# Two expert routers rebuilt around raw rows, token-major logits and Max8, with 47 matmuls on constant tiles beside them

**Profiler page.** How to read it: one execution, slowest core, us unless ns; L and a number is a source line. 1 busy time by engine, 2 the same in 40 slices (tenths; PEclk the granted TensorE clock), 3 DMA queues, 4 the chain that set the end, 5 groups by cost and what they waited for, 6 DMA issues and landing times.

```text
span 1050.8 us, 12256 instructions
## 1 busy us (share of the span) xinstructions
PE 915.4 (87%) x4545; PEld 492.6 (47%) x4545; DVE 300.2 (29%) x644; ACT 198.2 (19%) x428; POOL 36.1 (3%) x68
## 2 busy tenths in 40 slices
PE   6998979999999986999995999987778888877786
PEld 4676548555555553766543533333223333333232
DVE  3355345233333324204204312201111111111113
ACT  3232322212222112113411211101011101011002
POOL 4000320000000000000002000000000000000000
PEclk9999989999999999899997999999999999999998
DMA  9940441789999999843325599999999999999994
GB/s 322 352 155 1 168 173 46 320 361 421 423 422 422 423 420 398 312 153 113 119 101 212 202 404 420 421 422 422 422 422 422 422 422 422 422 422 422 422 421 179
DMA packets 61121, 340.08 MB, mean 324 GB/s; under 512 B 10300, under 2 KB 11344, under 8 KB 23840
## 3 DMA queue, kind: packets, MB, share of 16 engines
q1 hardware_dynamic: 55536, 337.60, 79.7%
q10 hardware_dynamic: 5136, 1.87, 0.7%
q0 software_dynamic: 416, 0.16, 0.1%
HBM read 338.56 MB, written 1.05 MB: 323 GB/s over the span
## 4 chain that ended last, share of the span: by engine, by line
PE 54%; DMA 37%; DVE 5%; ACT 2%; issue 1%; SPq 1%; DVEq 0%; ACTq 0%
DMA ring<-in_expert_w_up_dram 29%; PE ps L790 17%; PE ps L1663 8%; DMA ring<-in_w_up_dram 7%; PE ps L839 6%; PE ps L1806 5%; PE ps L1865 4%; PE ps L858 3%; PE ps L770 2%; PE ps L1653 1%; PE ps L1841 1%; ACT xs L1084 1%; PE ps L1045 1%; PE ps L1779 1%; PE ps L811 1%
## 5 line engine op out<-in xcount | busy, mean ns | idle before, releaser
L790 PE MATMUL ps<-ring,work 128*64 128x256 f32 (+1 forms) x2048 | 346.1, 488 | 73.1 <-DMA ring<-in_expert_w_gate_dram 31.7
L790 PEld LDWEIGHTS ps<-ring,work 128*64 128x64 f32 x2048 | 157.1, 137 | 265.5 <-issue 237.1
L839 PE MATMUL ps<-ring,work 128*64 128x512 f32 x744 | 170.6, 598 | 0.7 <-ACT work L614 0.7
L692 DVE TENSOR_TENSOR work<-work,ps 128x256 f32<-128x256 f32 (+1 forms) x32 | 17.8, 555 | 328.7 <-PE ps L790 328.7
L839 PEld LDWEIGHTS ps<-ring,work 128*64 128x64 f32 x744 | 52.6, 136 | 96.6 <-issue 95.4
L1663 PE MATMUL ps<-xT,ring 128*128 128x256 f32 (+1 forms) x384 | 89.7, 394 | 1.3 <-issue 1.3
L1663 PEld LDWEIGHTS ps<-xT,ring 128*128 128x128 f32 x384 | 75.3, 198 | 13.9 <-issue 2.4
L858 PE MATMUL ps<-parts 128*128 128x512 f32 x256 | 75.8, 418 | 1.6 <-DVE parts L713 1.6
L614 ACT ACTIVATE work<-ps 128x256 f32<-128x256 f32 (+1 forms) x32 | 15.7, 491 | 241.9 <-PE ps L819 241.9
L622 ACT ACTIVATE work<-ps,small 128x512 f32<-128x512 f32 x32 | 22.0, 687 | 199.2 <-PE ps L839 199.2
L1806 PE MATMUL ps<-ring,work 128*128 128x512 f32 x128 | 56.0, 595 | 2.1 <-ACT work L1334 1.7
(11 more groups left out here) (320 smaller groups left out, 623.7 us busy)
## 6 DMA issues: line engine op xcount, KB each, us to landing
ring<-in_expert_w_gate_dram SPq DMA_DIRECT2D x64, 1024.0 KB, 23.4
ring<-in_expert_w_up_dram SPq DMA_DIRECT2D x64, 1024.0 KB, 23.6
ring<-in_expert_w_down_dram SPq DMA_DIRECT2D x61, 1024.0 KB, 23.6
ring<-in_w_gate_dram SPq DMA_DIRECT2D x32, 1024.0 KB, 15.2
ring<-in_w_up_dram SPq DMA_DIRECT2D x32, 1024.0 KB, 16.9
ring<-in_w_down_dram SPq DMA_DIRECT2D x32, 1024.0 KB, 15.8
ring<-in_w_in_dram SPq DMA_DIRECT2D x18, 1024.0 KB, 15.8
ring<-in_w_out_dram SPq DMA_DIRECT2D x8, 1024.0 KB, 11.0
```

Source lines behind the costliest of these rows:

```text
L790: mm = pe.matmul(ps[CAP * e:CAP * e + CAP, 4 + which, 0:ff], slots, chunks[e][:, k, :], start=(k0 + k == 0), stop=(k0 + k == KC - 1), skip ...
L839: mm = pe.matmul(ps[CAP * e:CAP * e + CAP, 6 + half, :], hT[:, c0 + k, CAP * e:CAP * e + CAP], chunks[e][:, k, 512 * half:512 * half + 512 ...
```

**Timings so far.**

| what | us |
|---|---|
| median of 3 runs (1047.26 to 1051.18) | 1051.07 |
| the profiled execution's own time | 1052.49 |
| its span | 1050.8 |
| busy: TensorE / VectorE / ScalarE / GpSimd | 915.4 / 300.2 / 198.2 / 36.1 |
| mean granted clock of TensorE | 0.976 |
| GpSimd's split for the second router, first to last | 558.88 to 565.74 |

**Task.**

```python
g_prob = jax.nn.softmax((xt @ wg + bg).astype(f32), axis=-1)
g_top_p, g_top_i = lax.top_k(g_prob, 1)
grp = g_top_i[:, 0]
e_logits = (xt @ we + be).astype(f32).reshape(T, MOE_GROUPS, MOE_EXPERTS_PER_GROUP)
...
e_logits = jnp.take_along_axis(e_logits, idx, axis=1)[:, 0]
top_val, top_idx = lax.top_k(e_logits, MOE_TOP_K)
weights = g_top_p * jax.nn.softmax(top_val, axis=-1)
expert_id = grp[:, None] * MOE_EXPERTS_PER_GROUP + top_idx
```

**Modification.**

- TensorE transposes h itself (in front of both routers) instead of xs; what was made from it, the logits and the shared gate and up products, is multiplied by the row's 1/rms afterwards, where it is read out of PSUM. The transposes of both tiles stand before the logits of both. ScalarE evicts half of tile 0 instead of half of tile 1.
- The logits come out token-major (xT as the stationary side), so that their turn and ScalarE's bias step are gone; VectorE adds the bias, which is now loaded for all partitions.
- Routing takes the two best by Max8 over the masked logits, ties going to the lower index through a key (64 per hit less the expert's number) and a second Max8. The count matmuls read fp32r copies.
- GpSimd writes its split by column group, so that the gather's stationary tiles are contiguous; the gather takes tile 0 of four groups before it waits for tile 1's one-hot matrix, and uses more banks.
- The gain product of the first block's two output norms is made before the row's 1/rms is known, and one operation then scales it and adds it to h.
- 47 matmuls of 128x128 on two constant tiles, whose result nothing reads, stand in TensorE's program: 10 and 6 before the transposes of the first router's tiles, 5 between those of the second, 16 before its counts and 10 before its gather.

The diff, cut to its core (banks are GATHER_BANKS = (6, 0, 1, 2, 3, 5, 6, 0)):

```diff
                     pool.wait_ge(ev("xs_ready"), {"m1": 5, "m2": 9}[tag])
-                    pool.tensor_copy(xs_high[:, tt, :].bitcast(F32R), xs[:, tt, :]).then_inc(ev("xs_high"), 1)
+                    by_group = xs[:, tt, :].rearrange("p (q f) -> p f q", f=KC)
+                    pool.tensor_copy(xs_high[:, tt, :, :].bitcast(F32R), by_group).then_inc(ev("xs_high"), 1)
                     pool.wait_ge(ev("xs_high"), 2 * TURN[tag] - 1 + tt)
-                    pool.tensor_tensor(xs_low[:, tt, :].bitcast(F32R), xs[:, tt, :], xs_high[:, tt, :], ALU.subtract)\
+                    pool.tensor_tensor(xs_low[:, tt, :, :].bitcast(F32R), by_group, xs_high[:, tt, :, :], ALU.subtract)\
                         .then_inc(ev("xs_low"), 1)
 
...
-                for f in range(KC):
-                    if f == 0:
-                        pe.wait_ge(ev("onehot"), TT * TURN[tag])
-                    if f == 3:
-                        pe.wait_ge(ev("placed"), 5 * TURN[tag] - 1)
-                    if f >= 4:
-                        pe.wait_ge(ev("xgP_odd" if f % 2 else "xgP_even"), 4 * turn_ + (f - 4) // 2 + 1)
+                def part(f, tt):
                     for k, v in enumerate((xs_high, xs_low)):
-                        for tt in range(TT):
-                            mm = pe.matmul(ps[:, 4 + f % 4, :], v[:, tt, f::KC].bitcast(F32R),
-                                           onehot[:, tt, :].bitcast(F32R), start=(k + tt == 0), stop=(k + tt == 2))
-                    mm.then_inc(ev("gathered"), 1)
+                        mm = pe.matmul(ps[:, GATHER_BANKS[f], :], v[:, tt, f, :].bitcast(F32R),
+                                       onehot[:, tt, :].bitcast(F32R), start=(k + tt == 0), stop=(k + tt == 2),
+                                       skip_group_check=True)
+                    if tt:
+                        mm.then_inc(ev("gathered"), 1)
+
+                for tt in range(TT):
+                    pe.wait_ge(ev("onehot"), TT * turn_ + tt + 1)
+                    for f in range(4):
+                        part(f, tt)
+                for f in range(4, KC):
+                    if f >= 6:
+                        pe.wait_ge(ev("xgP_odd" if f % 2 else "xgP_even"), 4 * turn_ + 1)
+                    for tt in range(TT):
+                        part(f, tt)
...
-            E = lg[:, :, GROUPS:36]
+            X = lg[:, :, GROUPS:36]
+
+            def over(v, n):
+                return v.broadcast_to([P, TT, n])
+
+            def grouped(v):
+                return v.rearrange("p t (g e) -> p t g e", g=GROUPS)
+
+            ids4 = iota[:, 0:GROUPS].unsqueeze(1).broadcast_to([P, TT, GROUPS])
+            ids32 = iota[:, 0:EXPERTS].unsqueeze(1).broadcast_to([P, TT, EXPERTS])
+
+            chain(dve.memset(first_slot[:, 0:1], 0.0))
+            dve.wait_ge(ev("br"), 32 * TURN[tag])
+            dve.wait_ge(ev("router_pe"), 2 * TURN[tag] - 1)
+            for tt in range(TT):
+                last = dve.scalar_tensor_tensor(lg[:, tt, :], ps[:, 7, 36 * tt:36 * tt + 36], rstd[:, tt:tt + 1], br[:, :],
+                                                ALU.mult, ALU.add)
+                if tt == 0:
+                    last.then_inc(ev("router_diff"), 1)
+            chain(last)
+            dve.wait_ge(ev("router_diff"), 3 * TURN[tag] - 2)
+            chain(dve.tensor_reduce(r_gmax, A, AX, ALU.max))
+            dve.tensor_tensor(r_gd, A, over(r_gmax.unsqueeze(2), GROUPS), ALU.subtract).then_inc(ev("router_diff"), 1)
+
+            chain(dve.tensor_tensor(r_geq, A, over(r_gmax.unsqueeze(2), GROUPS), ALU.is_ge))
+            chain(dve.scalar_tensor_tensor(r_geq, r_geq, 64.0, ids4, ALU.mult, ALU.subtract))
+            chain(dve.tensor_reduce(r_gi, r_geq, AX, ALU.max))
+            chain(dve.tensor_tensor(r_gm, r_geq, over(r_gi.unsqueeze(2), GROUPS), ALU.is_lt))
+            chain(dve.scalar_tensor_tensor(grouped(em), r_gm.unsqueeze(3).broadcast_to([P, TT, GROUPS, PER_GROUP]), -1e30,
+                                           grouped(X), ALU.mult, ALU.add))
+
+            dve.max(best8[:, 0, :], em[:, 0, :]).then_inc(ev("best"), 1)
+            chain(dve.max(best8[:, 1, :], em[:, 1, :]))
+            dve.wait_ge(ev("best"), 2 * TURN[tag] - 1)
+            dve.tensor_tensor(r_dd, best8[:, :, 1], best8[:, :, 0], ALU.subtract).then_inc(ev("router_diff"), 1)
+            chain(dve.tensor_tensor(key, em, over(best8[:, :, 0:1], EXPERTS), ALU.is_ge))
+            chain(dve.tensor_tensor(e_t, em, over(best8[:, :, 1:2], EXPERTS), ALU.is_ge))
+            chain(dve.tensor_tensor(key, key, e_t, ALU.add))
+            chain(dve.scalar_tensor_tensor(key, key, 64.0, ids32, ALU.mult, ALU.subtract))
+            dve.max(best8[:, 0, :], key[:, 0, :]).then_inc(ev("best"), 1)
+            chain(dve.max(best8[:, 1, :], key[:, 1, :]))
+            dve.wait_ge(ev("best"), 2 * TURN[tag])
+            dve.tensor_tensor(routed.bitcast(F32R), key, over(best8[:, :, 1:2], EXPERTS), ALU.is_ge)\
+                .then_inc(ev("routed"), 1)
...
         def weigh_experts(dve, tag, chain):
...
+            chain(dve.tensor_tensor(mask1, key, best8[:, :, 0:1].broadcast_to([P, TT, EXPERTS]), ALU.is_equal))
+            chain(dve.tensor_tensor(mask2, key, best8[:, :, 1:2].broadcast_to([P, TT, EXPERTS]), ALU.is_equal))
...
         def route_scalar(act, tag):
-            act.wait_ge(ev("router_pe"), 3 * TURN[tag] - 2)
-            act.activation(lgT[0:36, :], ps[0:36, 6, 0:TOK], ACT.Identity, bias=br[:, :]).then_inc(ev("lgT"), 1)
-            act.wait_ge(ev("router_diff"), 2 * TURN[tag] - 1)
+            act.wait_ge(ev("router_diff"), 3 * TURN[tag] - 1)
             act.activation(r_ge, r_gd, ACT.Exp).then_inc(ev("router_exp"), 1)
-            act.wait_ge(ev("router_diff"), 2 * TURN[tag])
+            act.wait_ge(ev("router_diff"), 3 * TURN[tag])
             act.activation(r_e, r_dd, ACT.Exp).then_inc(ev("router_exp"), 1)
 
         def logits(pe, tag, tt):
 
             pe.wait_ge(ev("wr"), 32 * TURN[tag])
             for k in range(KC):
-                mm = pe.matmul(ps[0:36, 6, tt * P:(tt + 1) * P], wr[:, k, :], xT[:, k, META + tt * P:META + (tt + 1) * P],
-                               start=(k == 0), stop=(k == KC - 1))
+                mm = pe.matmul(ps[:, 7, 36 * tt:36 * tt + 36], xT[:, k, META + tt * P:META + (tt + 1) * P], wr[:, k, :],
+                               start=(k == 0), stop=(k == KC - 1), skip_group_check=True)
             if tt:
                 mm.then_inc(ev("router_pe"), 1)
 
-        def turn_logits(pe, tag):
-            pe.wait_ge(ev("lgT"), TURN[tag])
-            for tt in range(TT):
-                tr = pe.transpose(ps[:, 7, 36 * tt:36 * tt + 36], lgT[0:36, tt * P:(tt + 1) * P], ident[0:36, 0:36])
-            tr.then_inc(ev("router_pe"), 1)
-
         def positions_of(pe, tag):
 
+            pe.wait_ge(ev("count_tables"), 2)
             pe.wait_ge(ev("routed"), TURN[tag])
-            r0, r1 = routed[:, 0, :], routed[:, 1, :]
-            pe.matmul(ps[:, 7, 128:160], before[:, :], r0, start=True, stop=True)
-            pe.matmul(ps[:, 7, 160:192], before[:, :], r1, start=True, stop=False)
-            pe.matmul(ps[:, 7, 160:192], ones[:, :], r0, start=False, stop=True)
-            pe.matmul(ps[:, 7, 192:224], ones[:, :], r0, start=True, stop=False)
-            pe.matmul(ps[:, 7, 192:224], ones[:, :], r1, start=False, stop=True).then_inc(ev("router_pe"), 1)
+            r0, r1 = routed[:, 0, :].bitcast(F32R), routed[:, 1, :].bitcast(F32R)
+            tri, all_ = tri_r[:, :].bitcast(F32R), ones_r[:, :].bitcast(F32R)
+            pe.matmul(ps[:, 7, 128:160], tri, r0, start=True, stop=True, skip_group_check=True)
+            pe.matmul(ps[:, 7, 160:192], tri, r1, start=True, stop=False, skip_group_check=True)
+            pe.matmul(ps[:, 7, 160:192], all_, r0, start=False, stop=True, skip_group_check=True)
+            pe.matmul(ps[:, 7, 192:224], all_, r0, start=True, stop=False, skip_group_check=True)
+            pe.matmul(ps[:, 7, 192:224], all_, r1, start=False, stop=True, skip_group_check=True)\
+                .then_inc(ev("router_pe"), 1)
...
+        def idle_matmuls(pe, bank, count):
+
+            for _ in range(count):
+                pe.matmul(ps[:, bank, 0:P], before[:, :], ones[:, :], start=True, stop=True, skip_group_check=True)
...
         def turn_tokens(pe, tag, tt):
 
-            pe.wait_ge(ev("xs_ready"), STAGES_XS[tag] + tt + 1)
+            src, ready = (xs, (ev("xs_ready"), STAGES_XS["n2"] + tt + 1)) if tag == "n2" else \
+                (h, nth({"n1": "mixed1", "n3": "mixed2"}[tag], tt + 1))
+            pe.wait_ge(*ready)
             for k in range(KC):
-                tr = pe.transpose(ps[:, TURN_BANKS[tag][2 * tt + k // 4], k % 4 * P:(k % 4 + 1) * P], xs[:, tt, k::KC],
+                tr = pe.transpose(ps[:, TURN_BANKS[tag][2 * tt + k // 4], k % 4 * P:(k % 4 + 1) * P], src[:, tt, k::KC],
                                   ident[:, :])
                 if k % 4 == 3:
```

(123 more changed lines are left out.)

39 lines of the change are left out of this document (8 added, 31 removed).

**Estimate beforehand.** Both expert streams were taken as bound by DMA, restarting earlier after shorter routers. About 9 us (first router), 1.5 (between blocks) and 9.5 (second) sum to 20, less one for unseen waits: 1032 us, range 1026 to 1041.

**Effect.** Change in run time: -0.43%.

The changed kernel takes 1046.08 us (median of 20 runs, 1042.21 to 1050.90); before it was 1051.12 us in the same comparison (20 runs, 1046.93 to 1054.57). The ratio is 0.9957, 95% interval 0.9944 to 0.9970: 5.0 us faster, where I had forecast 19. One single execution further down (1099.46 us, with a granted clock of 0.836 where the five others of its kernel have 0.976 to 0.981) was in a slower state of the chip and is left out of every comparison.

What follows compares the result with a forecast made beforehand.

Steps and rivals of the forecast that it cites:

- What a router saves reaches the end: Both routers: each microsecond by which the first expert pair starts earlier restarts the DMA-bound stream earlier and should shorten the whole.
- Routing takes about 4.3 us with Max8: Second router, after the logits at 562.1 us: routing takes about 4.3 us instead of 5.5, ending at 566.4.
- GpSimd's split might take four times as long, and the gather would wait for it: Both routers, most plausible slower case: strided split takes four times 6.9 us, gathers wait, kernel some 1059 us; slower 0.03.
- Counts at the full clock, gather after tile 0's one-hot at 569.8, in all 9.5 us for the second router: Second router: counts done at 567.2 us, gather starts at 569.8 instead of 576.61; about 9.5 us saved with the shorter gather.
- The gather's own step: Second router's gather: takes 7.0 us instead of 9.88, as the constant matmuls hold the clock.
- First router, about 9 us: First router: shared gates start 7.4 us earlier, counts give 0.5, gather falls from 8.22 to about 7.0 us.
- The constant matmuls hold the clock: Second router: they keep TensorE's clock up, 0.59 in one such wait before, so the gather takes 7.0 us for 9.88.
- Between the blocks 1.5 us: Between the two blocks: the same reordering of gain product and root saves 1.5 us.

**Why the prediction was wrong.**

I had forecast 1032 us, 19 less than before; measured were 1046.08, 5.0 less. **The main cause is a collision of VectorE and GpSimd that the rebuilt router makes.** The logits now come earlier, while GpSimd still begins its split of xs when the last row of xs is there; so the routing runs beside the split instead of after it, and reading at a stride has made the split 3 us longer besides. In both routers three of the routing's tiny operations take 1.9 to 2.7 us each instead of 0.17, until GpSimd's running operation ends. With the split merely held back until the routing was done, the same three took 0.17 us each, and VectorE's next operations were held instead. With GpSimd's split taken over by ScalarE in both routers (low parts written as zeros, the gather's 32 matmuls kept) the kernel took 1032.66 us, 13.4 us below the change; with the second router's alone 1036.86. By the medians the collision thus costs 9.2 us in the second router and 4.2 in the first, nearly all of the 14 that were missing. The second figure is the less certain one: between traces the first router's gain is 2.2 us (44.41 to 42.20) or 3.9 (46.09 to 42.20), depending on which of two executions with the colliding first router it is taken from.

Point by point:

- "What a router saves reaches the end": right. The first pair of the second router started 9.87 us earlier in the traces, and the span was 9.9 us shorter; with ScalarE doing both splits it started 22.60 us earlier (563.89), and the span was 22.8 us shorter. The reason I gave, a transport that stands while a router works, was read from the gathers alone: before the change DMA moved 308 GB/s from 555 to 563 us and 234 from 563 to 570, and only 2 GB/s under the gather.
- "Routing takes about 4.3 us with Max8": this is the step that failed, and with it the silent assumption that GpSimd's work beside it costs nothing. It took 10.3 us from the first read of the logits to the table, against 5.5 before. The operations themselves were counted rightly: without GpSimd beside them it took 3.8 us (549.03 to 552.80). The trace of before had shown the effect once:

```profile
563.40 2.34 POOL L569 TENSOR_TENSOR parts<-xs,parts 128x1024 fp32r<-128x1024 f32 x1
...
565.28 0.48 DVE L965 TENSOR_TENSOR small<-work,small 128x8 f32<-128x8 f32 x1
...
565.88 0.17 DVE L954 SCALAR_TENSOR_TENSOR small<-small,iota 128x8 f32<-128x8 f32 x1
```

One subtraction on 8 elements took 0.48 us, where its neighbours take 0.17, and ended with a GpSimd operation (565.28 + 0.48 = 565.76 against 563.40 + 2.34 = 565.74). I had seen that row and not asked why.
- "GpSimd's split might take four times as long, and the gather would wait for it": the wrong fear. The stride made the split 9.9 us instead of 6.9, and no gather waited for it; what waited was VectorE, on which I had put no cost for GpSimd's work. With the contiguous split put back, the kernel took 1040.35 us, 5.7 less than the change.
- "Counts at the full clock, gather after tile 0's one-hot at 569.8, in all 9.5 us for the second router": it followed from the routing's length and fell with it. The sixteen constant matmuls ended long before the table was there, TensorE idled 6.96 us, the clock was at half for the counts and the ten matmuls that stand ahead of the gather, and these held the gather back by 1.8 us. The gather's own step was right: 7.28 us measured, 7.0 forecast. With GpSimd idle the stage took 21.3 us; my forecast amounts to 21.7.
- "First router, about 9 us": the shared gates did start as early as forecast. They began 15.8 us after the router's beginning instead of 23.6 (149.46 less 133.66, 158.78 less 135.18), 7.8 us less for 7.4 forecast. Then two things took some back: the counts waited for the table until 160.19, and tile 0's gates took 8.74 us instead of 7.17. What was left is 5.2 us; with ScalarE doing the splits it was 7.4. The rest of the 9 stays missing there too: tile 0's gates still took 8.30 us at a clock of 0.85, and the gather took 7.58 us, where I had put 7.0.
- "The constant matmuls hold the clock": only if the wait is about as short as they are. Beside the collision, leaving all 47 out gave 1044.25 us, no slower than with them: the second gather started 1.9 us sooner and took 9.69 us instead of 7.28. With the collision gone, leaving them out cost 5.3 us (1038.00 against 1032.66; in the traces 4.2 in the first router and 2.2 in the second).
- "Between the blocks 1.5 us": 1.4 in the pair of traces.

What the Trainium skill says on it, on the page "SBUF — State Buffer", section "Who interferes with whom": a VectorE instruction with two SBUF inputs contends with a GpSimd instruction that reads SBUF, because its second input comes through the read interface the two engines share, and the loser blocks for the whole instruction. The traces agree: 2.49 us against 0.17 for two inputs, ending with GpSimd's operation, 0.16 us for a reduction and 0.23 us for an operation whose other input is in PSUM. The same section names tensor_scalar as able to contend in its two-port mode. With GpSimd's split held back until after the routing, the 512-element tensor_scalar took 2.63 and 3.07 us, where it takes 0.48 alone; that fits, though no trace names the mode in which it ran.

**What to carry to other kernels.**

When a change moves a stage earlier, list what the other engines are doing at its new place, not only at its old one: an engine that shares no data with the stage can still hold it. Small VectorE operations with two SBUF inputs, in a serial chain, are the worst partners for long GpSimd operations, as each of them may wait for a whole one (2.69 us for 0.17 of work). A filler that keeps TensorE's clock up has to be as long as the wait that it fills; when TensorE still had to wait 7 us behind the filler, it was worth nothing: its last ten matmuls held the gather back by 1.8 us and shortened it by 2.4.

**What the runs showed of the hardware that was not expected.**

- VectorE's operations with two SBUF inputs wait for the end of the running GpSimd operation: 2.49, 1.87 and 2.69 us instead of 0.17. A float32 tensor_scalar of 512 elements a row with one tile as input waits as well (2.63 and 3.07 us for 0.48). GpSimd seems to be held too: with its split moved behind the routing, its own cast and subtraction grew from 2.04 and 2.84 us to 2.21 and 3.18 us where they ran beside VectorE's 512-element operations.
- A stride of eight float32 elements doubled GpSimd's cast (2.04 us for 1.04) and added a fifth to its subtraction (2.84 for 2.35). ScalarE's copy of the same strided row took 2.06 us, where its square over a contiguous row of that length takes 1.06; whether the stride or the operation makes the difference, no run separates.
- The gather's weight loads took 189 ns from contiguous tiles and 329 ns from tiles at a stride of eight. Yet the 32 matmuls with them took only 0.65 to 0.67 us longer (8.23 against 7.56, 7.93 against 7.28), as the loads run beside the matmuls: in the second gather, 7.93 us long, loads were busy for 7.68 us and matmuls for all of it.
